# List products moved from the first expert item to the 31st, half pages for four loads, bias products ahead of the fourth chunk

### What does this kernel compute?

```python
def moe_ffn(h, lw):
    logits = h.astype(jnp.float32) @ lw['w_router'].astype(jnp.float32) + lw['b_router'].astype(jnp.float32)
    top_v, top_e = lax.top_k(logits, TOP_K)
    gate = jax.nn.softmax(top_v, axis=-1).astype(h.dtype)
    ...
    def run_block(args):
        xb, e = args
        gu = xb @ lw['w_gu'][e] + lw['b_gu'][e]
        gt = jnp.minimum(gu[:, :D_EXPERT], SWIGLU_LIMIT)
        up = jnp.clip(gu[:, D_EXPERT:], -SWIGLU_LIMIT, SWIGLU_LIMIT)
        act = (up + 1.0) * gt * jax.nn.sigmoid(SWIGLU_ALPHA * gt)
        return act @ lw['w_dn'][e] + lw['b_dn'][e]
    ...
    return jax.ops.segment_sum(y_sorted, tok_sorted, num_segments=N)
```

### What was edited?

The list products and VectorE's part of them move from item 0 to item 30 (`LISTS`), where TensorE waits for their copies before its fourth chunk; item 0 scatters after its second chunk. Chunks 2 and 3 of item 1 and pages 3 and 5 of item 31 are loaded as two halves of 1 MB, item 1's first halves on a new `half_read`. The bias products stand before the wait for the fourth chunk, so the last chunk's products close the banks: `gu_ready` counts the gate half, and VectorE takes the up half on `moe_read`. The last activation product is two halves, each counted. Three semaphores are folded into a shared one.

```diff
+        HALVED = {1: (2, 3), NE - 1: (3, 5)}
+        LISTS = NE - 2
+        half_in = [sem(f"half_in{i}") for i in range(2)]
...
+            def load_half(c, e, s, h, n):
+                r = slice(2048 * h, 2048 * (h + 1))
+                if c < 4:
+                    src = wgu[bass.ds(e, 1), :, CH * c + r.start:CH * c + r.stop].rearrange("a p n -> p (a n)")
+                else:
+                    src = wdn[bass.ds(e, 1), c - 4, :, r].rearrange("a p n -> p (a n)")
+                sp.dma_start(slots[s][:, r], src).then_inc(half_in[n] if h else slot_in[s], 16)
...
             for c in range(2, 6):
-                sp.wait_ge(moe_read, c - 1)
-                load(c, 1, (6 + c) % SLOTS)
+                if c in HALVED[1]:
+                    sp.wait_ge(half_read, c - 1)
+                    load_half(c, 1, (6 + c) % SLOTS, 0, HALVED[1].index(c))
+                    sp.wait_ge(moe_read, c - 1)
+                    load_half(c, 1, (6 + c) % SLOTS, 1, HALVED[1].index(c))
+                else:
...
             for j in range(NE - 2, NE):
                 for c in range(6):
                     sp.wait_ge(moe_read, 6 * j + c - SLOTS + 1)
-                    load(c, j, (6 * j + c) % SLOTS)
+                    if c in HALVED.get(j, ()):
+                        load_half(c, j, (6 * j + c) % SLOTS, 0, HALVED[j].index(c))
+                        load_half(c, j, (6 * j + c) % SLOTS, 1, HALVED[j].index(c))
+                    else:
+                        load(c, j, (6 * j + c) % SLOTS)
...
-            def item(at, homes, first=False):
+            def item(at, homes, first=False, halved={}, lists=False):
                 pe.wait_ge(hg_ready, at(1, 1))
                 for c in range(4):
                     s, landed = homes[c]
+                    if c == 3:
+                        pe.wait_ge(sel_new, at(1, 2))
+                        for x in range(4):
+                            u, y = x // 2, x % 2
+                            pe_mm(bank[u][SLOT * y:SLOT * (y + 1), :], lhsT=pick[NE * u:NE * (u + 1), :],
+                                  rhs=brow[NE * u:NE * (u + 1), HALF * y:HALF * (y + 1)], start=False, stop=False, skip_group_check=True)
                     pe.wait_ge(slot_in[s], landed)
                     for kk in range(2):
+                        if kk == 1 and c in halved:
+                            pe.wait_ge(*halved[c])
...
-                                       start=(k == 0), stop=False, skip_group_check=True)
+                                       start=(k == 0), stop=(k == 7), skip_group_check=True)
+                            if k == 7 and x == 1:
+                                mm.then_inc(gu_ready, 1)
+                        if kk == 0 and first and c < 2:
+                            mm.then_inc(half_read, 1)
                     mm.then_inc(moe_read, 1)
-                    if first and c == 0:
-                        more_selections()
-                    if first and c == 1:
-                        more_products()
-                    if c == (2 if first else 0):
+                    if c == (1 if first else 0):
                         if first:
                             pe.wait_ge(stage("rest_in"), 128)
-                            pe.wait_ge(stage("rg_copied"), 1)
+                            pe.wait_ge(stage("blocks"), 2)
                         scatter(at)
+                    if lists and c == 1:
+                        pe.wait_ge(acc_added, at(4, 5))
+                        more_selections()
+                    if lists and c == 2:
+                        more_products()
+                        pe.wait_ge(stage("rg_copied"), 1)
 
                 pe.wait_ge(acc_added, at(4, 5))
-                pe.wait_ge(sel_new, at(1, 2))
-                for x in range(4):
-                    u, y = x // 2, x % 2
-                    mm = pe_mm(bank[u][SLOT * y:SLOT * (y + 1), :], lhsT=pick[NE * u:NE * (u + 1), :],
-                               rhs=brow[NE * u:NE * (u + 1), HALF * y:HALF * (y + 1)], start=False, stop=True, skip_group_check=True)
-                    if y == 1:
-                        mm.then_inc(gu_ready, 1)
                 gather_tile(2, GROW, True)
                 gather_prompt()
...
-                pe.wait_ge(act_ready, at(1, 1))
                 for y in range(2):
+                    pe.wait_ge(act_ready, at(2, 1 + y))
...
                     if m % 4 == 0:
                         pe.wait_ge(slot_in[s], landed)
+                    if m % 4 == 2 and 4 + m // 4 in halved:
+                        pe.wait_ge(*halved[4 + m // 4])
...
             choose(slice(0, 1)).then_inc(sel_new, 1)
-            further_blocks()
-            def item(j):
+            first_blocks()
+            def item(j, lists=False):
...
                 add(j)
-                dve.wait_ge(gu_ready, j * 2 + 1)
+                if lists:
+                    further_blocks()
+                dve.wait_ge(gu_ready, j + 1)
                 V.tensor_scalar(gmn[:, :], bank[0][:, :], 7.0, None, ALU.min).then_inc(gmin_ready, 1)
-                dve.wait_ge(gu_ready, j * 2 + 2)
+                dve.wait_ge(moe_read, j * 6 + 4)
...
-                V.tensor_tensor(act_[:, :].rearrange("p (q n) -> p n q", q=4), upc[:, :].rearrange("p (n q) -> p n q", q=4),
-                                sgm[:, :].rearrange("p (n q) -> p n q", q=4), ALU.mult).then_inc(act_ready, 1)
+                for y in range(2):
+                    w = slice(2 * y, 2 * y + 2)
+                    V.tensor_tensor(act_[:, :].rearrange("p (q n) -> p n q", q=4)[:, :, w], upc[:, :].rearrange("p (n q) -> p n q", q=4)[:, :, w],
+                                    sgm[:, :].rearrange("p (n q) -> p n q", q=4)[:, :, w], ALU.mult).then_inc(act_ready, 1)
...
-            K = for_items(dve, 0, item)
+            with dve.Fori(0, LISTS) as j:
+                item(j)
+            item(LISTS, True)
+            K = for_items(dve, LISTS + 1, item)
...
-            def further_blocks():
+            def first_blocks():
...
-                link(V.tensor_copy(gg[SROW, 2, 0:NE], bank[4][SROW, 0:NE]))
+                V.tensor_copy(gg[SROW, 2, 0:NE], bank[4][SROW, 0:NE]).then_inc(stage("blocks"), 1)
+                dve.wait_ge(stage("blocks"), 2)
                 link(V.tensor_copy(gg[:, 0:2, 0:NE], gate[:, 0:2, :]))
-                dve.wait_ge(stage("blocks"), 1)
+
+            def further_blocks():
+
                 dve.wait_ge(stage("route"), 4)
```

More of the change, by code:

```diff
@@ L340, in build_program @@
         ab_act = sem("ab_act")
-        bg_done = sem("bg_done")
         tr_ready = sem("tr_ready")
@@ L356, in build_program @@
             "act_steps": ("abT_copied", "qk_sig", "v_sig", "x32_ready", "krow_copied", "kpe_copied", "osr_copied", "os_copied", "shrow_copied"),
-            "dve_steps": ("upad_zero", "qk_silu", "v_silu", "cum_read", "on_root", "kpe_rot", "shw_biased", "lT_copied", "sdiag_ready", "rsc_ready", "v8_ready", "e1h_ready", "m1_ready", "items_ready"),
+            "dve_steps": ("upad_zero", "bg_done", "bgm_ready", "qk_silu", "l2_rs", "v_silu", "cum_read", "on_root", "kpe_rot", "shw_biased", "lT_copied", "sdiag_ready", "rsc_ready", "v8_ready", "e1h_ready", "m1_ready", "items_ready"),
             "pool_steps": ("x32_zero",),
@@ L431, in build_program @@
         gu_ready = sem("gu_ready")
+        half_read = sem("half_read")
+        HALVED = {1: (2, 3), NE - 1: (3, 5)}
+        LISTS = NE - 2
+        half_in = [sem(f"half_in{i}") for i in range(2)]
         sel_new = sem("sel_new")
@@ L507, in moe_loads @@
             for c in range(2, 6):
-                sp.wait_ge(moe_read, c - 1)
-                load(c, 1, (6 + c) % SLOTS)
+                if c in HALVED[1]:
[4 more added lines that the diff above has]
+                else:
+                    sp.wait_ge(moe_read, c - 1)
+                    load(c, 1, (6 + c) % SLOTS)
             with sp.Fori(0, GROUPS) as g:
@@ L631, in fixed @@
                 n = range(6 * j, 6 * j + 6)
-                item(lambda m, a: m * j + a, [(i % SLOTS, moe_base[i % SLOTS] + 16 * (i // SLOTS + 1)) for i in n], j == 0)
+                item(lambda m, a: m * j + a, [(i % SLOTS, moe_base[i % SLOTS] + 16 * (i // SLOTS + 1)) for i in n], j == 0,
+                     {c: (half_in[i], 16 if j == 1 else 32) for i, c in enumerate(HALVED.get(j, ()))}, j == LISTS)
             def grouped(g, r):
@@ L689, in build_program, with moe_vector @@
         LINKS = 2
-        def moe_vector(dve, further_blocks):
+        def moe_vector(dve, first_blocks, further_blocks):
             V = nc.vector
@@ L942, in spreads @@
                     spread(i)
-            pe.wait_ge(stage("l2_rs"), 1)
+            pe.wait_ge(*once("l2_rs"))
             pe.wait_ge(stage("ab_copied"), 1)
@@ L964, in _ @@
             turn_mod(7, 3)
-            pe.wait_ge(bg_done, 1)
+            pe.wait_ge(*once("bg_done"))
             pe.wait_ge(l2done, 2 * H - 1)
@@ L969, in _ @@
```

(12 more changed lines are left out.)

### What did one profiled run look like?

The page is one execution under the profiler, slowest core; times in us unless marked ns, Lnnn a source line. Parts: engine busy times, 40 slices in busy tenths (PEclk is TensorE's granted clock), DMA queues, the critical chain, the costliest instruction groups (busy, mean ns, idle before and its releaser), DMA issues.

```text
span 1554.7 us, 24429 instructions
## 1 busy us (share of the span) xinstructions
PE 1487.4 (96%) x9773; PEld 781.1 (50%) x9773; DVE 485.9 (31%) x1134; ACT 333.9 (21%) x792; POOL 6.8 (0%) x13
## 2 busy tenths in 40 slices
PE   6999889999999999999999999999999999999996
PEld 5788786776677686433333333333333333333333
DVE  2666557223301024331232222312322222221324
ACT  2432551223311103111111111111111111111113
POOL 0000000000000000000000000000000000000000
PEclk9999999999999999999999999999999999999999
DMA  9848543544599956999999999999999999999994
GB/s 395 348 163 343 212 165 156 211 135 125 198 320 375 349 247 227 363 423 426 429 428 428 428 429 429 428 430 428 428 428 430 427 429 428 429 427 430 428 428 180
DMA packets 60167, 541.39 MB, mean 348 GB/s; under 512 B 7202, under 2 KB 11810, under 8 KB 29506
## 3 DMA queue, kind: packets, MB, share of 16 engines
q1 hardware_dynamic: 59378, 534.65, 83.4%
q0 software_dynamic: 720, 5.76, 0.9%
HBM read 533.54 MB, written 6.84 MB: 348 GB/s over the span
## 4 chain that ended last, share of the span: by engine, by line
PE 75%; DMA 15%; DVE 7%; issue 2%; ACT 1%; SPq 0%; ACTq 0%; DVEq 0%
PE banks L576 22%; DMA ring<-w_gu 13%; PE banks L624 12%; PE banks L1385 9%; PE banks L927 5%; PE banks L556 4%; PE banks L1209 2%; DMA ring<-wpre 2%; DVE regA L734 2%; PE banks L595 2%; PE banks L1141 2%; PE banks L1025 2%; PE banks L846 2%; PE banks L1234 1%; DVE regA L732 1%
## 5 line engine op out<-in xcount | busy, mean ns | idle before, releaser
L576 PE MATMUL banks<-ring,regA 128*64 128x512 f32 x1536 | 342.6, 594 | 6.7 <-DMA ring<-w_gu 6.7
L576 PEld LDWEIGHTS banks<-ring,regA 128*64 128x64 f32 x1536 | 107.6, 137 | 221.0 <-issue 204.4
L707 DVE TENSOR_TENSOR regB<-regB,banks 128x528 f32<-128x528 f32 x128 | 81.5, 698 | 327.6 <-PE banks L556 327.6
L624 PE MATMUL banks<-ring,regC 128*64 128x512 f32 x768 | 170.1, 595 | 1.2
L673 ACT ACTIVATE regA<-regA 128x512 f32<-128x512 f32 x32 | 20.1, 630 | 524.4 <-DVE regA L729 524.4
L729 DVE TENSOR_SCALAR regA<-banks 128x512 f32<-128x512 f32 x32 | 22.1, 691 | 338.7 <-PE banks L595 338.7
L624 PEld LDWEIGHTS banks<-ring,regC 128*64 128x64 f32 x768 | 54.3, 137 | 101.5 <-issue 95.7
L531 PE MATMUL banks<-regC,regA 128*64 128x512 f32 (+1 forms) x396 | 97.1, 607 | 0.0
L927 PE MATMUL banks<-low,ring 128*128 128x264 f32 x320 | 72.2, 387 | 0.9 <-ACT regC L1631 0.9
L556 PE MATMUL banks<-regA,regC 64*128 64x264 f32 x512 | 71.6, 409 | 0.0
L927 PEld LDWEIGHTS banks<-low,ring 128*128 128x128 f32 x320 | 60.5, 190 | 12.1 <-issue 1.9
(11 more groups left out here) (519 smaller groups left out, 1730.4 us busy)
## 6 DMA issues: line engine op xcount, KB each, us to landing
ring<-w_gu SPq DMA_DIRECT2D x96, 2048.0 KB, 25.7
ring<-w_dn SPq DMA_DIRECT2D x48, 2048.0 KB, 27.6
ring<-wpre SPq DMA_DIRECT2D x41, 2048.0 KB, 13.2
regC<-w_gu SPq DMA_DIRECT2D x16, 2048.0 KB, 25.4
low<-w_gu SPq DMA_DIRECT2D x16, 2048.0 KB, 25.7
ring<-kvT SPq DMA_DIRECT2D x64, 256.0 KB, 4.6
ring<-kv SPq DMA_DIRECT2D x64, 256.0 KB, 6.2
regC<-w_dn SPq DMA_DIRECT2D x8, 2048.0 KB, 29.1
```

The lines of the kernel that those rows point to most:

```text
L576: mm = pe_mm(bank[x // 2][SLOT * (x % 2):SLOT * (x % 2 + 1), :], lhsT=hg[:, k % 4, SLOT * (k // 4):SLOT * (k // 4 + 1)], rhs=weights_k[:, ...
L624: mm = pe_mm(bank[5][SLOT * y:SLOT * (y + 1), :], lhsT=actT[:, m % 4, SLOT * (m // 4):SLOT * (m // 4 + 1)], rhs=slots[s][:, D * (m % 4) + ...
L707: V.tensor_tensor(pair, pair, banks[:, b:b + 2, 0:T], ALU.add).then_inc(acc_added, 1)
```

### How fast was the old version?

| what | value |
|---|---|
| time, median of 3 runs | 1558.06 us (1557.46 to 1559.52) |
| profiled execution, its own time | 1556.49 us |
| its span | 1554.7 us |
| PE (TensorE) busy | 1487.4 us, 96% |
| DVE (VectorE) busy | 485.9 us, 31% |
| ACT (ScalarE) busy | 333.9 us, 21% |
| chain that ended last | PE 75%, DMA 15%, DVE 7% |
| DMA busy share, 640 to 645 and 645 to 650 us | 0.76 and 0.59 |
| DMA busy share, 710 to 738 us and 1456 to 1484 us | 1.01 and 1.01 (427 and 428 GB/s) |
| from one item's down products to the next's, at 727.18 us and 755.44 us | 28.26 us |
| the same over two items, from 1412.85 us to 1471.58 us | 58.73 us |

### What happened to the run time?

The edit cost 0.96% of the run time.

The changed kernel takes 1575.03 us (median of 4 runs, 1571.78 to 1576.98) against 1558.79 us for the kernel before in the same comparison: the ratio is 1.0096, with a 95% interval of 1.0078 to 1.0114. It is slower by some 16 us. The profiled execution took 1576.98 us, with a span of 1575.2 us.

What follows compares the result with a forecast made beforehand. The prediction took the weight stream to bound the expert stage: -3.3 us at the start and +0.7 us in the tail sum to -2.6 us (-2.8 if the lists fit better). It took 1555.3 us, range 1553.2 to 1557.6.

Steps and rivals of the forecast that it cites:

- The step that failed: Tail behind the last fourth chunk: bias products moved ahead take out 0.95 us, leaving about 7.75 of 8.87 us with less waiting.
- the stream sets the time: Expert stage: DMA engines busy from 650 to 1530 us; TensorE's 28.26 us period waits up to the stream's 29.36 us.
- The start: Item 0: removing list products (3.1 us) and about 0.2 us of waiting starts the continuous weight stream some 3.3 us earlier.
- The wait for the activation: Item 0: split activation product and bias products in front take away about 0.2 us of waiting; in the tail, 0.18 us.
- The tail: Behind the last gate-up chunk: lists in item 30 delay item 31's fourth chunk 1.8 us, less 1.1 saved: 0.7 us longer.
- wait of 1.31 us for VectorE's copies: Item 30: TensorE waits about 1.35 us for the copies behind the list products, part of the lists' 4.45 us.
- The way to the other side: Item 30: lists chain VectorE and TensorE some 8 us instead of 4.45, eating the start's gain and ending at 1559 us.

### Why was the prediction wrong?

**The step that failed.** The prediction took the bias products out of the tail behind the last fourth chunk at 0.95 us (with 0.18 us less waiting, 7.75 us of 8.87 were to be left there) and put no cost on their new place: TensorE's own period was taken as 28.26 us, below the 29.36 us of the weight stream. That priced the bias by about the time between its start and the next 128-row products, 1.03 us, as if nothing else ran then. The timeline of the kernel before showed otherwise already: the gather's 9-row products started 0.03 us after the bias (778.54 and 778.51 us) and ended with it. With the bias left out of the kernel before, the period stayed at 28.25 us: the bias had been free. Placed alone, it takes 1.02 us, and the gather's 9-row products still take 1.01 us. The break ahead of the fourth chunk adds 0.15 us: the products from the second chunk to the end of the fourth, bias aside, take 10.60 us instead of 10.45. Some 0.3 us less waiting behind the fourth chunk comes off, which makes the 29.10 us. In the tail itself 8.44 us were left (1542.46 to 1550.90 us), not 7.75.

The Trainium skill, TensorEngine Tiling (Array Packing), section Key Properties, says of tiles of the array that "Different tiles can execute LdWeights and Matmul in parallel". The trace agrees: rows 0 to 31 and 32 to 63 (bias) and rows from 64 (gather) took 1.03 us together, and 1.02 and 1.01 us apart. The same section of the Trainium skill says that a change of the tiling mode drains the engine; the added 0.15 us beside the additional switches agrees in direction. That it is the different rows of the array which let the two groups overlap is read from these durations; no run changes the rows alone.

**Main cause.** The move of the bias products away from the gather's 9-row products ended their overlap, and the period of an item rose from 28.26 to 29.10 us. On the kernel before, this move alone made the way from item 0's first chunk to the end 12.0 us longer (949.3 against 937.3 us). In the changed kernel with the bias put back alone the period was 27.96 us, and the time fell from 1575.03 us to 1557.59 us, level with the kernel before (ratio 0.9998, interval 0.9980 to 1.0015). With the gather's 9-row products also moved ahead, to run beside the bias there, the period was 27.96 us too and the time 1558.06 us.

**Why a period below the stream's still costs.** Late in the kernel before, the weight stream feeds an item in 29.36 us, so 29.10 us looks harmless. But TensorE starts behind the stream and has to catch up. In the kernel before it gained 1.10 us per item, and it first waited for a page in item 21:

```profile
1227.89 3.65 PE L576 MATMUL banks<-ring,regA 128*64 128x512 f32 x16 [0.58 <-DMA ring<-w_gu]
```

(The prediction put this at about 1196 us; there the page was issued.) So it had begun some 22 us behind: 21 items of 1.10 us, less this wait. With the bias put back it gained 1.40 us per item and first waited in item 17:

```profile
1106.70 3.65 PE L599 MATMUL banks<-ring,regA 128*64 128x512 f32 x16 [0.98 <-DMA ring<-w_gu]
```

That makes some 23 us, nearly the same. Both are estimates from these rows. At 29.10 us it gains 0.26 us per item, some 8 us in all, and item 30, which takes 6.3 us more than the others, gives most of that back: it never catches up.

The sum comes out. From item 0's down products to item 31's the kernel before took 888.09 us, which is 12.0 us more than 31 periods of 28.26 us, for its waits. The changed kernel has no such waits, but 31 periods that are 0.84 us longer, 26.0 us, and the 6.3 us of item 30: 20.3 us more, and 908.41 us were measured. Item 0's stretch from its first chunk to its down products took 2.6 us less, which leaves 17.7 us; from item 0's first chunk to the end 17.6 us were measured (954.9 against 937.3).

The stream itself ended at about the same time in both: the DMA share was 0.91 from 1525 to 1530 us and 0.03 in the next 5 us in the kernel before, 0.94 and 0.12 in the changed one. At 1530 us TensorE was about to start item 31's down products before, and is only in item 31's first chunk now.

The landing times agree: DMA issues of the kernel before and then of the changed one (KB each, median us from issue to landing):

```profile
ring<-w_gu SPq DMA_DIRECT2D x96, 2048.0 KB, 25.7
```

```profile
ring<-w_gu SPq DMA_DIRECT2D x93, 2048.0 KB, 15.2
```

A slot was given back late enough that a page issued now lands in 15.2 us rather than 25.7; with the bias put back alone it was 30.1 us. The prediction said that the stream sets the time, which held for the kernel before, and did not ask how much the period could grow before it no longer did.

**The start: right.** The prediction said that the lists taken out of item 0 let the stream run on 3.3 us earlier. With the bias put back, the load issued at 646.17 us before was issued at 642.44 us, 3.73 us earlier. In the changed kernel item 0's stretch from its first chunk to its down products shrank by 2.63 us (24.87 to 22.24), the rest being taken back by the bias. The wait for the activation, put at about 0.2 us, shrank by more: with the bias put back alone the period is 0.30 us below that of the kernel before.

**The tail: right in kind, too small.** The prediction said that the lists cost 4.45 us in item 30 and that item 31 reaches its fourth chunk 1.8 us late. The lists cost 4.47 us (1.57 us of products behind the second chunk, 2.90 us of products and waiting behind the third), but the fourth chunk behind them then ran slowly. Changed kernel, timeline, item 30:

```profile
1508.59 0.75 PE L1603 MATMUL banks<-regA 32*128 32x17 f32 x6
...
1510.65 1.09 PE L595 MATMUL banks<-regC,regA 32*64 32x512 f32 x8 [1.31 <-DVE regA L2447]
1511.66 5.35 PE L605 MATMUL banks<-low,regA 128*64 128x512 f32 x16
```

Its busy time by stretch (stretch; length, PE, PEld, DVE, ACT, POOL busy, granted clock of TensorE, DMA share, GB/s):

```profile
1508.00:1511.00 3.00, 1.69 (x16) 1.33 (x20) 1.53 (x9) 0.00 (x0) 0.00 (x0) 1.00 1.00 426
1511.00:1514.00 3.00, 3.00 (x16) 0.82 (x10) 0.00 (x0) 0.00 (x0) 0.00 (x0) 0.73 0.99 421
1514.00:1517.00 3.00, 3.00 (x12) 0.68 (x9) 0.69 (x1) 0.00 (x0) 0.00 (x0) 0.70 0.98 412
1517.00:1520.00 3.00, 3.00 (x16) 0.81 (x15) 2.53 (x5) 0.69 (x2) 0.00 (x0) 1.00 1.02 426
```

The wait of 1.31 us for VectorE's copies was foreseen. Behind it the granted clock was 0.73 and then 0.70 for two stretches of 3 us; taken in half microseconds it was 0.50, the lower level of 1.2 GHz, from 1512.5 to 1515.5 us. The chunk took 5.35 us where others take 3.65: 1.70 us not in the sum. With the bias put back alone the same chunk took 5.35 us too, and 5.85 us where the gather's 9-row products were moved ahead to the bias. With the bias put back alone item 31's fourth chunk began at about 1521.8 us (1514.80 us plus two chunks of 3.48 us), some 3.9 us after the landing that the stream's 29.36 us per item, counted from 1459.10 us, would give (an estimate), not 1.8. So the start's gain of 3.7 us was given back: item 31's down products began at 1530.07 us, against 1530.40 us before. This is why the rest of the change, without the bias move, makes no difference that was measured.

**The way to the other side** that was named, a chain of lists in item 30 of some 8 us instead of 4.45, was not the one taken, though item 30 with its 6.3 us did add to the loss.

### What carries over to other kernels?

Before moving a small group of products, look whether its records overlap in time with the next group's: narrow products were free here beside narrow products on other rows of the array, and cost their full length elsewhere. Move such groups together. Where a transfer stream binds late, reckon how far the engine is behind it at the start and how many items it has to catch up; a period just below the stream's is not slack.

### What did the runs show of the hardware?

The granted clock made a difference between runs of one kernel that is not small beside the 16 us looked into. In the run with the gather's 9-row products moved ahead to the bias, TensorE was at 0.50, the lower level of 1.2 GHz, ahead of item 0:

```profile
600.00:605.00 5.00, 5.00 (x41) 3.20 (x40) 2.36 (x14) 3.52 (x6) 0.00 (x0) 1.00 0.90 374
605.00:610.00 5.00, 5.00 (x18) 1.80 (x18) 3.68 (x17) 1.27 (x3) 0.00 (x0) 0.55 1.02 321
610.00:615.00 5.00, 5.00 (x27) 3.39 (x25) 2.17 (x10) 2.71 (x5) 0.00 (x0) 0.50 1.02 433
615.00:620.00 5.00, 5.00 (x13) 1.02 (x12) 0.51 (x4) 0.00 (x0) 0.00 (x0) 0.50 0.41 174
```

Ahead of the fall it was busy for all of the 5 us; the kernel before, as busy from 600 to 605 us, went through the same code at 1.00. The two single runs, without the bias and with the bias moved alone, had such a stretch too; what sets it off is open. Beside these runs the kernel before took between 1556.54 us, at a granted clock of 0.997 over the span, and 1566.74 us, at 0.991. Counting from item 0's first chunk freed the comparison from it: for the kernel before without its bias products and with them it was 937.2 and 937.3 us.
